# Four weight units per pass over x, and squares kept in PSUM, where a stage begins with a norm

### Which function is being tuned?

```python
def rms_norm_2(x, g):
    xf = x.astype(jnp.float32)
    y = xf * lax.rsqrt(jnp.mean(xf * xf, axis=-1, keepdims=True) + NORM_EPS)
    return (y * g.astype(jnp.float32)).astype(x.dtype)
...
        x = x + (g_a * y_attn + g_b * y_conv) @ w_out[l]
        x = x + conv_ffn(rms_norm_2(x, norm2_g[l]), ffn_w_up[l], ffn_dw_w[l], ffn_dw_b[l], ffn_w_down[l])
```

### What does the change do?

Four things are changed. (1) In j0 to j3 one pass over x feeds four weight units instead of one: products of four units are interleaved tile by tile, into four PSUM banks, and extra slots, in SBUF that is free at that time, hold the units that are rounded ahead. In j1 the pass makes both of the next operands, `hh` and `h2h`, where before the second had a pass of its own. (2) Squares are written to PSUM banks, and VectorE adds them up in `tmp[7]`; one set of matmuls with a single output column sums the partitions, between the last products, where before each tile had a sum with ones over 512 columns. The inverse root is formed on 4 columns and spread by matmuls with the identity. (3) In the token root the last tile is squared straight from its PSUM bank, the table of the square root is loaded before the last tiles, and the diagonal matrix falls away. (4) At the merged branches the next operand is made tile by tile behind the products of `w_out` instead of in a pass after them. The feed-forward's gate and up products also take turns on four banks instead of two.

```diff
+    FIRST = {"F0": 26, "B": 92, "F1": 124, "C": 190}
+    OWN_AT = {"F0": (72, 80, 64), "B": (0, 8, 16), "F1": (48, 56, 36), "C": (0, 8, 16)}
+    slot, before, last_in = [], [], {}
+    for u in range(n_units):
+        own = [(n, i) for n in FIRST for i, d in enumerate(((-4, 0), (-3, 1), (3,))) if u - FIRST[n] in d]
+        if own:
+            j = own[0]
+            at = R + KB * OWN_AT[j[0]][j[1]]
+            slot.append(slot[last_in[j]] if j in last_in else
+                        (sb(f"own_hi{u}", [P, 1024], at, F32R), sb(f"own_lo{u}", [P, 1024], at + 4 * KB, F32R)))
+        else:
+            j = min((0, 1), key=lambda i: last_in.get(i, -1))
+            slot.append((whi[j], wlo[j]))
+        before.append(last_in.get(j))
+        last_in[j] = u
...
@@ -331,14 +359,15 @@
         if u >= n_units:
             return
         e.wait_ge(*raw_in[u % 2].at(u))
-        if u >= 2:
-            e.wait_ge(*proj.at(("unit", u - 2)))
-        e.activation(whi[u % 2][:, :], raw[u % 2][:, :], ACT.Copy).then_inc(*w_hi.done(u))
+        if before[u] is not None:
+            e.wait_ge(*proj.at(("unit", before[u])))
+        own_slot_free(e, u)
+        e.activation(slot[u][0][:, :], raw[u % 2][:, :], ACT.Copy).then_inc(*w_hi.done(u))
 
...
-    def fill_clock(e, n):
+    def fill_clock(e, n, bk):
         for _ in range(n):
-            e.matmul(bank[5][:, :], ones, cst[:, 0:T], start=True, stop=True)
-    def add_square(e, key, m):
+            e.matmul(bank[bk][:, 0:P], ones, ident, start=True, stop=True)
+    def token_sums_pe(e, bk, src, first, last):
+        for t in range(QT):
+            mm = e.matmul(bank[bk][:, t:t + 1], src[:, t * P:(t + 1) * P], ones[:, 0:1], start=first and t == 0,
+                          stop=last and t == QT - 1, skip_group_check=True)
+        return mm
+    def spread_tokens_pe(e, bk, key, col):
+        e.wait_ge(*stats.at((key, "tokens")))
+        for t in range(QT):
+            mm = e.matmul(bank[bk][:, t * P:(t + 1) * P], stat[:, col + t:col + t + 1].to_broadcast([P, P]), ident,
+                          start=True, stop=True)
+        mm.then_inc(*summed.done((key, "inverse")))
+    def add_square(e, key, m, through):
 
         e.wait_ge(*squared.at((key, m)))
         if m > 1:
             e.wait_ge(*formed.at((key, "sq", m - 1)))
-        e.tensor_tensor(tmp[7][:, :], tmp[7][:, :], tmp[m % 2][:, :], ALU.add).then_inc(*formed.done((key, "sq", m)))
...
+        e.tensor_tensor(tmp[7][:, :], tmp[7][:, :], through[m % len(through)][:, :], ALU.add).then_inc(*formed.done((key, "sq", m)))
...
+    def token_root_pe(e, key, spare, sums):
...
-            e.matmul(bank[7][:, t:t + 1], tmp[7][:, t * P:(t + 1) * P], ones[:, 0:1], start=t == 0, stop=False,
-                     skip_group_check=True)
+        token_sums_pe(e, sums, tmp[7], True, False)
         e.wait_ge(*squared.at((key, KD - 1)))
-        for t in range(QT):
-            mm = e.matmul(bank[7][:, t:t + 1], tmp[(KD - 1) % 2][:, t * P:(t + 1) * P], ones[:, 0:1], start=False,
-                          stop=t == QT - 1, skip_group_check=True)
-        mm.then_inc(*summed.done((key, "tokens")))
-        fill_clock(e, 2)
-        e.wait_ge(*formed.at((key, "diagonal")))
-        e.matmul(bank[7][:, :], ones, tmp[7][:, :], start=True, stop=True).then_inc(*summed.done((key, "inverse")))
-        fill_clock(e, 2)
-    def token_root_act(e, key, src):
+        token_sums_pe(e, sums, tmp[0], False, True).then_inc(*summed.done((key, "tokens")))
+        fill_clock(e, 2, spare)
+        spread_tokens_pe(e, 7, key, 12)
+        fill_clock(e, 10, spare)
+    def root_table_act(e, key):
         e.activation(stat[:, 28:29], cc("eps"), ACT.Sqrt).then_inc(*made.done((key, "table")))
-        square_tile(e, key, KD - 1, src)
+    def token_root_act(e, key, sums):
         e.wait_ge(*summed.at((key, "tokens")))
-        e.activation(stat[:, 12:16], bank[7][:, 0:QT], ACT.Sqrt, scale=1.0 / D, bias=cc("eps"))\
+        e.activation(stat[:, 12:16], bank[sums][:, 0:QT], ACT.Sqrt, scale=1.0 / D, bias=cc("eps"))\
             .then_inc(*made.done((key, "root")))
 
     def token_root_dve(e, key):
         e.wait_ge(*made.at((key, "root")))
         e.reciprocal(stat[:, 12:16], stat[:, 12:16]).then_inc(*stats.done((key, "tokens")))
-        e.wait_ge(*stats.at((key, "tokens")))
-        e.tensor_tensor(tmp[7][:, :].rearrange("p (t c) -> p t c", t=QT), ident.unsqueeze(1).to_broadcast([P, QT, P]),
-                        stat[:, 12:16].unsqueeze(2).to_broadcast([P, QT, P]), ALU.mult).then_inc(*formed.done((key, "diagonal")))
...
     def out_act(e, key):
-        for m in range(KD):
+        for m in range(KD - 1):
             round_unit(e)
+            if m in (1, 2, 3):
+                round_unit(e)
             e.wait_ge(*evicted.at((key, m)))
-            if m < KD - 1:
-                square_tile(e, key, m, y[:, m, :])
-        token_root_act(e, key, y[:, KD - 1, :])
+            square_tile(e, key, m, y[:, m, :], bank[2:4])
+            if m == KD - 3:
+                root_table_act(e, key)
+        e.wait_ge(*proj.at((key, KD - 1)))
+        act_square(e, tmp[0], bank[(KD - 1) % 2][:, :], (key, KD - 1))
+        round_unit(e)
+        token_root_act(e, key, 7)
 
     def out_dve(e, key):
         for m in range(KD):
-            e.wait_ge(*proj.at((key, m)))
+            if m == KD - 1:
+                add_square(e, key, m - 1, bank[2:4])
+            e.wait_ge(*(squared.at((key, m)) if m == KD - 1 else proj.at((key, m))))
             e.tensor_copy(y[:, m, :], bank[m % 2][:, :]).then_inc(*evicted.done((key, m)))
-            if m >= 2:
-                add_square(e, key, m - 1)
+            if 2 <= m < KD - 1:
+                add_square(e, key, m - 1, bank[2:4])
         token_root_dve(e, key)
 
...
-    def join_pe(e, key, bk, out_key):
+    def join_pe(e, key, outs):
+        us = [next_unit(e) for _ in outs]
+        def of_high(k, i):
+            bk, out_key, second = outs[i]
+            wh, wl = (w[:, k * P:(k + 1) * P] for w in slot[us[i]])
+            h = h2h if second else hh
+            e.wait_ge(*high.at((key, "second", k) if second else (key, k)))
+            e.matmul(bank[bk][:, :], wh, h[:, k, :], start=k == 0, stop=False)
+            e.matmul(bank[bk][:, :], wl, h[:, k, :], start=False, stop=False)
+        def of_low(k, i):
+            bk, out_key, second = outs[i]
+            e.wait_ge(*low.at((key, "second", k) if second else (key, k)))
+            mm = e.matmul(bank[bk][:, :], slot[us[i]][0][:, k * P:(k + 1) * P], (h2l if second else hl)[:, k, :],
+                          start=False, stop=k == KD - 1)
+            if k == KD - 1:
+                mm.then_inc(*proj.done(out_key, ("unit", us[i])))
+        for k in range(KD):
+            for i in range(len(outs)):
+                of_high(k, i)
+            if k < KD - 1:
+                for i in range(len(outs)):
+                    of_low(k, i)
+        of_low(KD - 1, 2)
+        of_low(KD - 1, 3)
+        e.wait_ge(*formed.at((key, "sq", KD - 1)))
+        token_sums_pe(e, 6, tmp[7], True, True).then_inc(*summed.done((key, KD - 1)))
...
+    def project_and_root_pe(e, bk, hb, lb, out_key, key):
         u = next_unit(e)
         for k in range(KD):
-            e.wait_ge(*low.at((key, k)))
...
-            if k == KD - 1:
-                mm.then_inc(*proj.done(out_key, ("unit", u)))
-            e.wait_ge(*squared.at((key, k)))
-            pe_sum(e, 6, tmp[k % 2][:, :], k == 0, k == KD - 1, (key, k))
-    def join_act(e, key, gain):
+            if k == 1:
+                spread_tokens_pe(e, 6, key, 16)
+            mm = product(e, u, k, bank[bk][:, :], hb[:, k, :], lb[:, k, :], k == 0, k == KD - 1)
+        mm.then_inc(*proj.done(out_key, ("unit", u)))
+    def join_act(e, key, gain, through, second=None, both=True):
         for k in range(KD):
             e.wait_ge(*joined.at((key, k)))
             e.activation(hh[:, k, :], x[:, k, :], ACT.Copy, scale=gg(gain, k)).then_inc(*high.done((key, k)))
-            if k >= 2:
-                e.wait_ge(*summed.at((key, k - 2)))
-            act_square(e, tmp[k % 2], x[:, k, :], (key, k))
-        act_root(e, rs[0], (key, KD - 1))
+            square_tile(e, key, k, x[:, k, :], through)
+            if second:
+                e.activation(h2h[:, k, :], x[:, k, :], ACT.Copy, scale=gg(second, k)).then_inc(*high.done((key, "second", k)))
+        join_root_act(e, key, both)
+    def join_root_act(e, key, both=True):
+        e.wait_ge(*summed.at((key, KD - 1)))
+        e.activation(stat[:, 16:20], bank[6][:, 0:QT], ACT.Sqrt, scale=1.0 / D, bias=cc("eps"))\
+            .then_inc(*made.done((key, "root")))
+        round_unit(e)
+        e.wait_ge(*summed.at((key, "inverse")))
+        e.activation(rs[0][:, :], bank[6][:, :], ACT.Copy).then_inc(*made.done((key, "inv")))
+        if both:
+            round_unit(e)
 
...
-    def join_dve(e, key, before, post, gain):
```

(149 more changed lines are left out.)

93 lines of the change are left out of this document (48 added, 45 removed).

### Where does the old version spend its time?

One profiled execution on the slowest core, in us unless ns is written; L12 is line 12 of the kernel. 1 busy time (PEld: TensorE's weight loads), 2 busy tenths in 40 slices (PEclk: granted clock), 3 DMA queues, 4 the chain that ended last, 5 costly groups with the idle time before them and its releaser, 6 DMA issues.

```text
span 2157.4 us, 22435 instructions
## 1 busy us (share of the span) xinstructions
PE 2049.1 (95%) x8948; PEld 1588.3 (74%) x8948; DVE 978.3 (45%) x1620; ACT 739.9 (34%) x1189; POOL 736.6 (34%) x311
## 2 busy tenths in 40 slices
PE   6888999999988998999999999999998999999998
PEld 4666688888866776778888876877555778888886
DVE  5654444442126554254443117973444536555312
ACT  4444322222225444332222223233455234333221
POOL 2222244444432332334444432432010343444442
PEclk9999999999999999999999999998899999999999
DMA  3411223322222222223222222321000122222232
GB/s 134 147 49 40 68 88 98 98 98 96 94 75 69 88 88 69 78 68 98 98 95 95 95 97 88 98 79 49 10 30 20 63 94 87 95 94 96 98 98 88
DMA packets 51815, 178.59 MB, mean 83 GB/s; under 512 B 5472, under 2 KB 5488, under 8 KB 51456
## 3 DMA queue, kind: packets, MB, share of 16 engines
q1 hardware_dynamic: 45264, 163.07, 23.2%
q10 hardware_dynamic: 6448, 14.09, 1.9%
HBM read 175.00 MB, written 6.33 MB: 84 GB/s over the span
## 4 chain that ended last, share of the span: by engine, by line
PE 85%; DVE 10%; ACT 3%; issue 1%; DMA 0%; ACTq 0%; DVEq 0%; SPq 0%
PE bank L352 24%; PE bank L353 24%; PE bank L354 24%; PE bank L375 2%; PE bank L440 2%; DVE hl L483 1%; PE bank L466 1%; DVE x L972 1%; PE bank L426 1%; DVE tmp L1742 1%; DVE tmp L970 1%; PE bank L1141 1%; PE bank L1127 1%; PE bank L775 1%; DVE rs L479 1%
## 5 line engine op out<-in xcount | busy, mean ns | idle before, releaser
L341 POOL TENSOR_TENSOR wlo<-raw,whi 128x1024 fp32r<-128x1024 f32 x307 | 736.4, 2399 | 1399.1 <-ACT whi L336 1399.1
L336 ACT ACTIVATE whi<-raw 128x1024 fp32r<-128x1024 f32 x307 | 325.7, 1061 | 1054.7 <-PE bank L354 1048.6
L352 PE MATMUL bank<-hh,whi 128*128 128x512 f32 x1576 | 633.0, 402 | 37.9 <-DVE hl L483 29.2
L353 PE MATMUL bank<-hl,whi 128*128 128x512 f32 x1576 | 618.8, 393 | 0.0
L354 PE MATMUL bank<-hh,wlo 128*128 128x512 f32 x1576 | 618.3, 392 | 0.0
L352 PEld LDWEIGHTS bank<-hh,whi 128*128 128x128 f32 x1576 | 299.4, 190 | 139.2 <-issue 32.8
L353 PEld LDWEIGHTS bank<-hl,whi 128*128 128x128 f32 x1576 | 299.4, 190 | 64.3 <-issue 4.6
L354 PEld LDWEIGHTS bank<-hh,wlo 128*128 128x128 f32 x1576 | 299.0, 190 | 63.0
L460 DVE TENSOR_TENSOR tmp<-bank,rs 128x512 f32<-128x512 f32 x159 | 109.4, 690 | 266.7 <-PE bank L354 260.4
L352 PE MATMUL bank<-fh,whi 128*128 128x512 f32 x528 | 205.4, 389 | 0.0
L353 PE MATMUL bank<-fl,whi 128*128 128x512 f32 x528 | 205.4, 389 | 0.0
(11 more groups left out here) (222 smaller groups left out, 2101.0 us busy)
## 6 DMA issues: line engine op xcount, KB each, us to landing
raw<-stream SPq DMA_DIRECT2D x307, 512.0 KB, 3.4
bias_scratch<-rel_scratch ACTq DMA_DIRECT2D x1, 4096.0 KB, 17.9
biasB<-bias_scratch ACTq DMA_DIRECT2D x16, 256.0 KB, 2.8
x<-x_in SPq DMA_DIRECT2D x2, 1024.0 KB, 9.9
w<-w_in ACTq DMA_DIRECT2D x2, 1024.0 KB, 6.0
out<-y ACTq DMA_DIRECT2D x8, 256.0 KB, 2.1
cst<-consts_in ACTq DMA_DIRECT2D x1, 577.5 KB, 7.1
gn<-gains_in ACTq DMA_DIRECT2D x1, 318.5 KB, 4.4
```

What stands on the lines that cost most here:

```text
L336: e.activation(whi[u % 2][:, :], raw[u % 2][:, :], ACT.Copy).then_inc(*w_hi.done(u))
L341: e.tensor_tensor(wlo[u % 2][:, :], raw[u % 2][:, :], whi[u % 2][:, :].bitcast(F32), ALU.subtract)\
L352: e.matmul(o, wh, h, start=first, stop=False)
L353: e.matmul(o, wh, l, start=False, stop=False)
```

### How long did it take before?

| what | measured |
|---|---|
| median time | 2161.3 us |
| the profiled execution: time, span | 2159.52 us, 2157.4 us |
| busy: TensorE matmul, VectorE, ScalarE, GpSimd | 95%, 45%, 34%, 34% of the span |
| one weight unit, 24 products | 5.44 us (copies of the outputs begin at 239.32 and 244.76 us) |
| an fp32 sum with ones over 512 columns, 128 x 512 (L466) | 592 ns median; in a pair 1.02 us |
| GpSimd's low part of a unit (L341) | 2399 ns mean |
| VectorE add or multiply, one operand in PSUM (L460) | 690 ns mean |
| VectorE multiply, all operands in SBUF, in the feed-forward (L1073) | 2411 ns mean |
| TensorE waits for `hl` (L352 on L483) | 29.2 us in 31 waits, the longest 14.8 |
| TensorE waits for `tmp` of the squares' sum (L898 on L885) | 9.7 us in 2 waits |

### What was expected?

TensorE, 95% busy, was taken to bound the kernel. Gains of 9 + 19 + 2.5 (roots, last norm), 24 + 6 (joins) and 6 (merge) made 66.5 us, less 3 for stalls: 2098 us, range 2084 to 2122.

### What happened to the run time?

New time over old: 0.9748, so faster.

The changed kernel takes 2105.37 us, the median of four runs (2103.86 to 2109.48), against 2159.26 us for the kernel before in four runs (2156.57 to 2162.64): a ratio of 0.9748 with a 95% interval of 0.9735 to 0.9761, 53.9 us less. The profiled execution has a span of 2102.9 us, 54.5 less than before.

What follows compares the result with a forecast made beforehand.

Steps and rivals of the forecast that it cites:

- The token roots: Squares from PSUM, early table or rounding, no diagonal: 4.5 us less at both attention outputs, 9.5 less at two feed-forward ends.
- the last norm: The norm at the kernel's end was forecast to give 2.5 us.
- The merge: At the merged branches, an operand made tile by tile removes TensorE's stand and slow matmuls: 8 us, less 2.
- The join: Passes j0 to j3: four units run level with VectorE at about 2.7 us a tile; 8 us less, in j1 about 6.
- The step that failed is j3: Fourth pass, before the convolution: four units end about 26 us after the start instead of 34, 8 us less.
- the add of 2.42 us: After a feed-forward part, before j1: an add that waits for ScalarE and is as long as a GpSimd operation.
- The 3 us taken off for stalls between the engines: Deduction of 3 us from the summed gain of 66.5 us, for stalls between evenly loaded engines.
- The prediction's strongest way to a slower kernel: GpSimd rounding in the passes stretches VectorE's SBUF steps from 0.75 to 2.4 us: 2200 us; slower given 0.03.

### Why was the prediction right, and where it missed?

The forecast was 2098 us, in a range of 2084 to 2122; the kernel takes 2105.4, 54 us less instead of 63.

Measured by stretches of the two profiles, the gain has two main parts of about the same size. The four passes over x (j0 to j3, at the attention outputs and the feed-forward ends), each with the stage behind it, gave 25.0 us. The token roots ahead of the passes (the sum of squares per token, its root and its spreading) and the last norm gave 23.5. The stretch with the merge gave 5.8.

In the passes the cause is that TensorE now works on four weight units while VectorE goes through the tiles, and that the fp32 sums of squares no longer take TensorE's time there. It was shown by putting each back. With one unit in the pass and the other three behind it, and in each tile one fp32 matmul of the size of the old sum, read by nobody, the kernel took 2157.6 us, 52 more (in j3, the fourth pass, a later inverse root adds to it). With four units and such a matmul in each tile it took 2132.3, 27 more: about 7 us in each of the four passes.

The two only work together. In the four passes and the stages behind them the first of these kernels is 27.8 us slower than the kernel before and the second 3.8; what they gain on it they gain at the roots and the merge. One unit in the pass and no sums took 2169.2 us, more than the kernel before: TensorE then stood about 1 us in each tile, its granted clock fell, a mean of 0.72 in that stretch, and 11.7 us of the loss went when the extra matmul kept it at 1.00 there. And the added squares lengthen a tile on VectorE from 2.05 to 2.65 us, 4.8 us a pass, which pays only where TensorE has units to fill it.

In the token roots the trace shows what went. At the first attention output, 13.72 us before and 9.62 after, the table of the square root (1.28 us) is loaded ahead of the last tile instead of behind it, the diagonal matrix (0.69 us) is gone, and the spreading takes 1.16 us instead of 1.91. With the squares in SBUF instead of PSUM this root took 12.72 us. What the other parts give one by one is not shown.

- The join was forecast to give 8 us in j0, j2 and j3 and 6 in j1. It gave 8.4, 7.5 and 7.7 in j0, j2 and j1: the tile of 2.65 us (forecast 2.7) and a level TensorE, busy 25.32 of 25.50 us, are what was assumed.
- The step that failed is j3: 1.4 us instead of 8. It was sized as if TensorE's units bounded what follows, as in the feed-forward. Behind j3 comes the convolution, whose steps fill VectorE, and ScalarE held its first step up for 4.72 us behind a rounding that waited for TensorE. VectorE's longer tile delays it too: its first product with the new inverse root came 27.8 us after the start of the pass, where it came 24.1 before. With ScalarE's order changed there, the sigmoid first and two units rounded ahead of the gate that waits for the taps, the kernel took 2099.4 us, 5.9 less, and the stretch 7.4 us less than before. With only TensorE's wait for a unit cut from 5.5 us to 0.6 it took 2105.7, the same: VectorE's late start then bounds the stage alone.
- The token roots were forecast at 4.5 us after the attention outputs, 9.5 after the feed-forward parts and 2.5 at the end, 30.5 in all; they gave 23.5. The mechanism held: at the first feed-forward part 17.25 us became 8.38, of which about 2 are the clock's and not sure to come (in two kernels with the same root it took 10.4 and 10.6). The sizes were too large everywhere (4.1 and 3.6 us at the attention outputs), and most where the clock fell: at the second feed-forward part the same sums took 3.23 us instead of 1.95 and the spreading 1.91 instead of 1.21, and 17.25 became 10.81. The last norm gave 0.5 us, with a spreading of 1.90 us; in the kernel with the sigmoid first, where it took 1.16, the last norm still gave only 1.2 of the 2.5.
- That the add of 2.42 us was held up by GpSimd was inferred from its length. In the kernel before, GpSimd's operation ran from 627.13 to 629.47, and the add that began at 627.60 ended 0.55 us after it. With the squares back in SBUF the adds that met GpSimd took 1.6 to 2.6 us instead of 0.69, and the kernel 8.8 us more.
- The merge gave 5.8 us where 6 were forecast. The prediction took the 6.3 us behind the last product of `w_out` for a stand; about 4.2 were a wait and 2.1 the old fp32 sum, and both went. From that product to the last one of the next unit 13.62 us became 5.44, 8.2 less where 8 were forecast, and the new sums and the spreading took about 2 back.
- The 3 us taken off for stalls between the engines brought the number nearer by luck: in the pass of j0 TensorE is idle for 0.18 us.
- The prediction's strongest way to a slower kernel, VectorE's SBUF steps stretched to 2.4 us through the passes, didn't come: GpSimd is nearly idle in them, busy for 1.19 us of 25.50 in j0, because the units are rounded before the pass.

### What carries over to other kernels?

Where a fast engine waits for a slower one tile by tile, give it more independent work per tile until the two are level, and take from it first what another engine can do; either step alone may lose, through the clock or through the longer tile. Before counting such time as a gain, look at what bounds the next stage, and at each engine's queue at the seam: an instruction that waits for one engine holds up all behind it that others wait for. When two waits sit in one place, removing one shows only the other.

### What did the runs show of the hardware?

- With one unit in the pass and no sums, TensorE waited 0.50, 1.09 and 1.07 us in the first tiles of j0, and its granted clock fell on the way, from 1.00 (252 to 256 us) to 0.50 (from 260 us on); products then started 0.43 us apart instead of 0.23. In the same pass with one fp32 matmul more per tile, and waits of 0.23 to 0.83 us, it stayed at 1.00.
- Roots of the same program ran at different clock levels. In the changed kernel and the five others that leave them as they are, the first root after a feed-forward part took 8.38 to 10.58 us and the second 8.90 to 10.81. The wait before the sums doesn't decide it: the sums took 1.95 us behind a wait of 1.71 us (the second root, with the sigmoid first) and 3.13 behind 1.52 (the first root, with one unit in the pass and no sums). So differences of about 2 us in such a root can't be put down to a change of the program.
- VectorE's add of two SBUF tiles that begins inside a GpSimd operation waits it out (2.48 against 0.69 us), and the same add with one operand in PSUM doesn't.
